# RG-LRU gates through tanh, and a second convolution staging buffer, in a two-layer decoder trunk

### What does this kernel compute?

```python
def rglru_mixer(x, conv_buf, h0, w_in, conv_w, conv_b, w_a, b_a, w_i, b_i, lam, w_out):
    gate_br, xb = jnp.split(x @ w_in, 2, axis=-1)            # 1024 -> 2 x 1280
    gate_br = jax.nn.gelu(gate_br, approximate=True)
    xp = jnp.concatenate([conv_buf, xb], axis=1)
    xc = conv_b + sum(conv_w[j] * xp[:, j:j + T] for j in range(4))
    r = sigmoid(einsum(xcb, w_a) + b_a)                      # 8 blocks of 160
    i = sigmoid(einsum(xcb, w_i) + b_i)
    log_a = -LRU_C * r * softplus(-lam)
    a = exp(log_a)
    u = sqrt(-expm1(2.0 * log_a)) * (i * xc)
    h_t = a_t * h_{t-1} + u_t                                # a scan over time
    y = (gate_br * hs) @ w_out
```

### What does the change do?

Sigmoid is written as 0.5 + 0.5 tanh(x/2): the gate evictions compute Tanh with halved bias and scale 0.5, and the constants 0.5 and 1 that are left go into the bias and scale of the two Exp and into two VectorE operations, which turn from tensor_tensor into scalar_tensor_tensor. Three small constant tables are made at the start. The staging tile gets a second buffer, which lies in the LayerNorm's scratch `lns`, and the chunks take the two in turn.

```diff
+        fw.op("dve", ... pder_t[:, 116:126] = 0.5 * b_a
+        fw.op("dve", ... pder_t[:, 126:136] = 0.5 * b_i
+        fw.op("dve", ... pder_t[:, 136:146] = 0.5 * pder_t[:, 96:106]
...
-            xp = [arena.alloc([XPW], F32) for _ in range(1)]
+            xp = [arena.alloc([XPW], F32), lns_t[:, :, :].rearrange("p a b -> p (a b)")[:, 0:XPW]]
...
-            xp_b = [fw.abuf(f"xp{i}") for i in range(1)]
+            xp_b = [(fw.abuf("xp0"),), (lns_b[0], lns_b[1], lns_b[2])]
...
-                    xpt, xpb = xp[0], xp_b[0]
+                    xpt, xpbs = xp[F % 2], xp_b[F % 2]
...
                     fw.op("dve", lambda e, xpt=xpt, F=F: e.tensor_copy(out=xpt[:, 0:3], in_=cc_t[:, F, :]),
-                          reads=(cc_b,), writes=(xpb,))
-                    fw.dma(xps[:, :, 0:3], sconv_d[:, F, g * SG:(g + 1) * SG, :], xpb, write=True)
+                          reads=(cc_b,), writes=xpbs)
+                    fw.dma(xps[:, :, 0:3], sconv_d[:, F, g * SG:(g + 1) * SG, :], xpbs[0], write=True, extra=xpbs[1:])
...
-                            out=r_t[:, c0:c0 + n], in_=pr[:, 0:n], func=AF.Sigmoid, bias=PT("b_a", F, F + 1), scale=1.0),
-                            reads=(prb, ptab_b), writes=(tmb[0],))
+                            out=r_t[:, c0:c0 + n], in_=pr[:, 0:n], func=AF.Tanh, bias=pder_t[:, 116 + F:117 + F], scale=0.5),
+                            reads=(prb, pder_b), writes=(tmb[0],))
...
-                            out=i_t[:, c0:c0 + n], in_=pi_[:, 0:n], func=AF.Sigmoid, bias=PT("b_i", F, F + 1), scale=1.0),
-                            reads=(pib, ptab_b), writes=(tmb[1],))
+                            out=i_t[:, c0:c0 + n], in_=pi_[:, 0:n], func=AF.Tanh, bias=pder_t[:, 126 + F:127 + F], scale=0.5),
+                            reads=(pib, pder_b), writes=(tmb[1],))
...
-                    ... e.activation(out=a2_t[:, :], in_=r_t[:, :], func=AF.Exp, scale=c2F),
+                    ... e.activation(out=a2_t[:, :], in_=r_t[:, :], func=AF.Exp, scale=cF, bias=cF),
-                    ... e.activation(out=r_t[:, :], in_=r_t[:, :], func=AF.Exp, scale=cF),
+                    ... e.activation(out=r_t[:, :], in_=r_t[:, :], func=AF.Exp, scale=chF, bias=chF),
...
-                    ... e.tensor_tensor(out=i_t[:, :], in0=i_t[:, :], in1=xc[:, fo, :], op=ALU.mult),
+                    ... e.scalar_tensor_tensor(out=i_t[:, :], in0=i_t[:, :], scalar=1.0, in1=xc[:, fo, :],
+                                               op0=ALU.add, op1=ALU.mult),
-                    ... e.tensor_tensor(out=i_t[:, :], in0=i_t[:, :], in1=a2_t[:, :], op=ALU.mult),
+                    ... e.scalar_tensor_tensor(out=i_t[:, :], in0=i_t[:, :], scalar=0.5, in1=a2_t[:, :],
+                                               op0=ALU.mult, op1=ALU.mult),
```

More of the change, by code:

```diff
@@ L471, in build_program @@
         ptab_t = sb("ptab", [128, PT_W], F32)
-        pder_t = sb("pder", [128, 48 + 48 + 10 + 10], F32)
+        pder_t = sb("pder", [128, 48 + 48 + 10 + 10 + 30], F32)
         ident_t = sb("ident", [128, 128], BF16)
@@ L573, in build_program @@
                                                scalar2=None, op0=ALU.mult), reads=(pder_b,), writes=(pder_b,))
+        fw.op("dve", lambda e: e.tensor_scalar(out=pder_t[:, 116:126], in0=PT("b_a"), scalar1=0.5, scalar2=None, op0=ALU.mult),
+              reads=(ptab_b,), writes=(pder_b,))
+        fw.op("dve", lambda e: e.tensor_scalar(out=pder_t[:, 126:136], in0=PT("b_i"), scalar1=0.5, scalar2=None, op0=ALU.mult),
+              reads=(ptab_b,), writes=(pder_b,))
+        fw.op("dve", lambda e: e.tensor_scalar(out=pder_t[:, 136:146], in0=pder_t[:, 96:106], scalar1=0.5, scalar2=None, op0=ALU.mult),
+              reads=(pder_b,), writes=(pder_b,))
         fw.op("dve", lambda e: e.memset(s32_t[:], 0.0), writes=tuple(s32_b))
@@ L1065, in rglru @@
                             fw.op("act", lambda e, pg=pg, n=n, c0=c0, xpt=xpt: e.activation(
-                                out=xpt[:, 3 + c0:3 + c0 + n], in_=pg[:, 0:n], func=AF.Copy), reads=(pgb,), writes=(xpb,))
+                                out=xpt[:, 3 + c0:3 + c0 + n], in_=pg[:, 0:n], func=AF.Copy), reads=(pgb,), writes=xpbs)
                         else:
@@ L1069, in rglru @@
                                 out=xps[:, :, 3:7], in_=pg[:, 0:SCOL].rearrange("p (b t) -> p b t", b=SG), func=AF.Copy),
-                                reads=(pgb,), writes=(xpb,))
+                                reads=(pgb,), writes=xpbs)
                     cw = lambda j, F=F: PT("conv_w", j * 10 + F, j * 10 + F + 1)
@@ L1076, in rglru @@
                             out=dst, in_=src_of(3), func=AF.Identity, bias=cbias, scale=cw(3)),
-                            reads=(xpb, ptab_b), writes=(xc_b[fc],))
+                            reads=xpbs + (ptab_b,), writes=(xc_b[fc],))
                         for j in (2, 1, 0):
@@ L1080, in rglru @@
                                 out=dst, in0=src_of(j), scalar=cw(j), in1=dst, op0=ALU.mult, op1=ALU.add),
-                                reads=(xpb, ptab_b, xc_b[fc]), writes=(xc_b[fc],))
+                                reads=xpbs + (ptab_b, xc_b[fc]), writes=(xc_b[fc],))
                     fw.op("act", lambda e, fc=fc: e.activation(out=xcb[:, fc, :], in_=xc[:, fc, :], func=AF.Copy),
@@ L1084, in rglru @@
                     fw.op("dve", lambda e, xpt=xpt, F=F: e.tensor_copy(out=cc_t[:, F, :], in_=xpt[:, PG:PG + 3]),
-                          reads=(xpb,), writes=(cc_b,))
+                          reads=xpbs, writes=(cc_b,))
                     fw.op("dve", lambda e, xps=xps, F=F: e.tensor_copy(out=cvs[:, F, :, :], in_=xps[:, :, 4:7]),
-                          reads=(xpb,), writes=(cvs_b,))
+                          reads=xpbs, writes=(cvs_b,))
                 fw.tag = "rec.lru"
@@ L1109, in rglru @@
                         fw.op("act", lambda e, pr=pr, n=n, c0=c0, r_t=r_t, F=F: e.activation(
-                            out=r_t[:, c0:c0 + n], in_=pr[:, 0:n], func=AF.Sigmoid, bias=PT("b_a", F, F + 1), scale=1.0),
-                            reads=(prb, ptab_b), writes=(tmb[0],))
+                            out=r_t[:, c0:c0 + n], in_=pr[:, 0:n], func=AF.Tanh, bias=pder_t[:, 116 + F:117 + F], scale=0.5),
+                            reads=(prb, pder_b), writes=(tmb[0],))
                         fw.op("act", lambda e, pi_=pi_, n=n, c0=c0, i_t=i_t, F=F: e.activation(
-                            out=i_t[:, c0:c0 + n], in_=pi_[:, 0:n], func=AF.Sigmoid, bias=PT("b_i", F, F + 1), scale=1.0),
-                            reads=(pib, ptab_b), writes=(tmb[1],))
+                            out=i_t[:, c0:c0 + n], in_=pi_[:, 0:n], func=AF.Tanh, bias=pder_t[:, 126 + F:127 + F], scale=0.5),
+                            reads=(pib, pder_b), writes=(tmb[1],))
                     cF = pder_t[:, 96 + F:97 + F]
                     c2F = pder_t[:, 106 + F:107 + F]
-                    fw.op("act", lambda e, r_t=r_t, a2_t=a2_t, c2F=c2F: e.activation(out=a2_t[:, :], in_=r_t[:, :], func=AF.Exp, scale=c2F),
+                    chF = pder_t[:, 136 + F:137 + F]
+                    fw.op("act", lambda e, r_t=r_t, a2_t=a2_t, cF=cF: e.activation(out=a2_t[:, :], in_=r_t[:, :], func=AF.Exp, scale=cF, bias=cF),
                           reads=(tmb[0], pder_b), writes=(tmb[2],))
-                    fw.op("act", lambda e, r_t=r_t, cF=cF: e.activation(out=r_t[:, :], in_=r_t[:, :], func=AF.Exp, scale=cF),
+                    fw.op("act", lambda e, r_t=r_t, chF=chF: e.activation(out=r_t[:, :], in_=r_t[:, :], func=AF.Exp, scale=chF, bias=chF),
                           reads=(tmb[0], pder_b), writes=(tmb[0],))
@@ L1123, in rglru @@
                           reads=(tmb[2], ctab_b), writes=(tmb[2],))
-                    fw.op("dve", lambda e, i_t=i_t, fo=fo: e.tensor_tensor(out=i_t[:, :], in0=i_t[:, :], in1=xc[:, fo, :], op=ALU.mult),
+                    fw.op("dve", lambda e, i_t=i_t, fo=fo: e.scalar_tensor_tensor(out=i_t[:, :], in0=i_t[:, :], scalar=1.0, in1=xc[:, fo, :],
+                                                                                 op0=ALU.add, op1=ALU.mult),
                           reads=(tmb[1], xc_b[fo]), writes=(tmb[1],))
-                    fw.op("dve", lambda e, i_t=i_t, a2_t=a2_t: e.tensor_tensor(out=i_t[:, :], in0=i_t[:, :], in1=a2_t[:, :], op=ALU.mult),
+                    fw.op("dve", lambda e, i_t=i_t, a2_t=a2_t: e.scalar_tensor_tensor(out=i_t[:, :], in0=i_t[:, :], scalar=0.5, in1=a2_t[:, :],
+                                                                                     op0=ALU.mult, op1=ALU.mult),
                           reads=(tmb[1], tmb[2]), writes=(tmb[1],))
```

### Where does the old version spend its time?

One profiled execution on the slowest core, in us unless ns is written; L12 is line 12 of the kernel. 1 busy time (PEld: TensorE's weight loads), 2 busy tenths in 40 slices (PEclk: granted clock), 3 DMA queues, 4 the chain that ended last, 5 costly groups with the idle time before them and its releaser, 6 DMA issues.

```text
span 4471.2 us, 58628 instructions; the slowest of 8 cores (4450.4 to 4471.2 us)
## 1 busy us (share of the span) xinstructions
PE 3358.3 (75%) x19904; PEld 1580.0 (35%) x19904; DVE 1669.7 (37%) x3049; ACT 1508.1 (34%) x2085; POOL 633.6 (14%) x506
## 2 busy tenths in 40 slices
PE   7976756759979945569769667657599798556796
PEld 3433322324434422234334333223244344222343
DVE  1144354452142245541311443544521422455413
ACT  2233333333132155532232333333321321555322
POOL 2101210201111111111021012102011111111110
PEclk9986767869989977789989878668699899777898
DMA  6421442234323312223263214422343233123232
GB/s 189 131 91 39 145 148 70 84 104 160 123 95 140 107 49 62 83 104 125 74 209 122 92 56 143 151 90 71 118 151 137 99 127 100 49 68 96 104 131 78
DMA packets 151844, 482.61 MB, mean 108 GB/s; under 512 B 43520, under 2 KB 43648, under 8 KB 122624
## 3 DMA queue, kind: packets, MB, share of 16 engines
q1 hardware_dynamic: 151552, 478.85, 31.8%
HBM read 434.15 MB, written 44.65 MB: 107 GB/s over the span
## 4 chain that ended last, share of the span: by engine, by line
PE 62%; DVE 16%; ACT 8%; DMA 5%; issue 5%; POOL 1%; DVEq 0%; SPq 0%; ACTq 0%; POOLq 0%
PE ps L589 61%; DMA s_arena<-sret 3%; DVE s_xa L627 2%; DVE s_xa L624 2%; DVE s_arena L1079 2%; DVE s_arena L926 2%; ACT s_xb L634 2%; DVE s_s L869 1%; DVE s_lns L616 1%; DVE s_arena L1128 1%; DVE s_arena L980 1%; DMA s_stg<-f1in 1%; DMA s_arena<-sconvT 1%; PE ps L972 1%; ACT s_arena L908 1%
## 5 line engine op out<-in xcount | busy, mean ns | idle before, releaser
L589 PE MATMUL ps<-s_xb,s_wb 128*128 128x512 bf16 (+1 forms) x10944 | 1732.1, 318 | 437.3 <-ACT s_xb L634 175.3
L589 PEld LDWEIGHTS ps<-s_xb,s_wb 128*128 128x128 bf16 x10944 | 818.8, 98 | 1351.3 <-issue 533.0
L589 PE MATMUL ps<-s_arena,s_wb 128*128 128x512 bf16 (+1 forms) x5784 | 949.4, 324 | 224.4 <-ACT s_arena L1109 94.0
L541 POOL CAST s_wb<-s_stg 128x2048 bf16<-128x2048 f32 (+5 forms) x336 | 479.0, 1431 | 3593.3 <-PE ps L589 1590.0
L589 PEld LDWEIGHTS ps<-s_arena,s_wb 128*128 128x128 bf16 x5784 | 438.6, 99 | 734.1 <-issue 317.6
L679 DVE TENSOR_TENSOR s_arena<-ps,s_arena 128x512 bf16<-128x512 f32 x528 | 260.7, 521 | 1049.3 <-PE ps L589 960.2
L677 ACT ACTIVATE s_arena<-ps 128x512 bf16<-128x512 f32 x528 | 244.1, 463 | 894.6 <-PE ps L589 887.7
L538 ACT CAST s_wb<-s_stg 128x2048 bf16<-128x2048 f32 (+2 forms) x176 | 255.4, 1453 | 634.8 <-PE ps L589 476.6
L694 DVE SCALAR_TENSOR_TENSOR s_xa<-ps,s_xa 128x512 f32<-128x512 f32 (+1 forms) x192 | 94.8, 522 | 546.0 <-PE ps L589 546.0
L589 PE MATMUL ps<-s_arena 128*128 128x512 bf16 (+3 forms) x592 | 213.5, 489 | 62.3 <-DVE s_arena L885 60.8
L634 ACT ACTIVATE s_xb<-s_xa,s_ptab 128x512 bf16<-128x512 f32 (+1 forms) x240 | 162.1, 679 | 135.6 <-DVE s_xa L627 115.7
(11 more groups left out here) (95 smaller groups left out, 2113.6 us busy)
## 6 DMA issues: line engine op xcount, KB each, us to landing
s_stg<-f1in SPq DMA_DIRECT2D x88, 1024.0 KB, 5.9
s_stg<-f2in SPq DMA_DIRECT2D x88, 1024.0 KB, 6.1
s_stg<-retin SPq DMA_DIRECT2D x48, 1024.0 KB, 6.0
s_stg<-f1out SPq DMA_DIRECT2D x64, 704.0 KB, 5.4
s_stg<-f2out SPq DMA_DIRECT2D x64, 704.0 KB, 5.0
s_arena<-sret SPq DMA_DIRECT2D x64, 512.0 KB, 6.1
ret_s<-s_arena SPq DMA_DIRECT2D x64, 512.0 KB, 4.5
s_stg<-recin SPq DMA_DIRECT2D x40, 512.0 KB, 3.7
```

Source lines behind the costliest of these rows:

```text
L541: fw.op(ce, lambda e, o=wb_t[w][:, 0:nelem], a=stg_t[s][:, 0:nelem]: e.tensor_copy(out=o, in_=a), reads=(stg_b[s],), writes=(wb_b[w],))
L589: ins = e.matmul(out_ap, l, r, start=(i == 0), stop=(i == n - 1))
```

### How long did it take before?

| what | before |
|---|---|
| timed executions | 4473.06 and 4622.57 us |
| the profiled execution's own time | 4472.75 us |
| its span, slowest core (all cores 4450.4 to 4471.2) | 4471.2 us |
| TensorE busy | 3358.3 us (75%) |
| VectorE busy | 1669.7 us (37%) |
| ScalarE busy | 1508.1 us (34%) |
| GpSimd busy | 633.6 us (14%) |
| chain that ended last | PE 62%, DVE 16%, ACT 8%, DMA 5%, issue 5% |

### Did it help?

The edit hardly moved the run time (-0.32%).

The change makes the kernel faster by a third of a per cent: the ratio of the time after to the time before is 0.9968, with a 95% interval of 0.9958 to 0.9977. The medians of all timed executions are 4462.31 us (18) and 4479.13 us (17); some executions of each kernel were disturbed and ran longer, and the ratios leave those out. The profiled execution spans 4459.0 us, against 4471.2 before.

What follows compares the result with a forecast made beforehand. TensorE was taken to hold most of the time, with ScalarE and VectorE pacing the RG-LRU parts changed. Per group, 8.5 us less 2 left about 6.5, 13 in both: 4473 to about 4460 us, range 4440 to 4480.

Steps and rivals of the forecast that it cites:

- The convolution gains nothing: RG-LRU convolution: the second staging tile removes no link of copy, DMA and eviction, the copy being last in VectorE's stream; no gain.
- Tanh shares a set with Exp: LRU tiles: one of three 1.28 us table loads a tile goes, so ScalarE needs 9.08 us instead of 10.36.
- The wait that VectorE could give back: LRU tiles: of VectorE's 13.2 us wait for the square root in a group's ten tiles, about 8.5 us comes back.
- The dearer VectorE operations: LRU tiles: two operations a tile become scalar_tensor_tensor, about 0.1 us dearer each, costing 2 us a group.
- VectorE then sets the tiles' pace: LRU tiles: after the change VectorE, no longer ScalarE, determines the time from tile to tile; no separate size given.
- The sum: Both groups of LRU tiles: 8.5 us less 2 leaves about 6.5 us a group, 13 us in both, 0.3%.

### Why was the prediction right, and which terms were mis-sized?

**The main cause.** Written through tanh, the gates need two table loads in a tile of the LRU where the sigmoid needed three, and ScalarE, which had no idle time there, goes from 10.36 to 9.17 us a tile. With the load brought back by one Sigmoid among the evictions, ScalarE took 10.55 us a tile and the kernel 1.0003 times the time before (0.9992 to 1.0014); without that load the same kernel takes 0.9968. ScalarE is thus 1.19 us a tile faster, but a half of five tiles gains only 2.8 us, because VectorE soon becomes the slower engine: it waits for the square root in the four first tiles alone, where it had waited in 13 of 20. The Trainium skill lists tanh in the set of exp and also in that of sigmoid ("ScalarE: Activation LUTs", the section on table sets). The traces agree: 40 loads in the 20 tiles after the change, 60 before.

**The convolution gains nothing: right, but for about 1 us that stays open.** The prediction said that the copy of the carried columns stands last in VectorE's stream and leads the chain of copy, DMA and eviction, so that a second tile takes no link away. With the second tile alone the kernel took 1.0003 times the time before (0.9992 to 1.0013). With two tiles and the copy and DMA of the next chunk put ahead of the taps it took 0.9925 times (0.9912 to 0.9939), so the place of the copy and its DMA is what keeps the second tile from helping.

**Tanh shares a set with Exp: right.** ScalarE's pace was forecast as 9.08 us, the old pace less one load. It is 9.17: the two Exp, which now take a bias column beside the scale column, went from 1175 to 1267 ns each, and the load took 1.38 us of a tile (10.55 less 9.17). That is a little more than its own 1.28: without the load, Exp starts 0.06 us before the eviction ahead of it has ended; with it, the load starts 0.02 us after that eviction and Exp 0.01 us after the load. The Trainium skill gives about 93 ns for each operand that is such a column ("ScalarE: Activation LUTs", "What ACT_TABLE_LOAD costs"); the trace agrees with 92. The same section of the Trainium skill puts every switch of sets at 2.66 us with a drain; here the measurement differs and decides, and it says 1.38.

**The wait that VectorE could give back: mis-sized.** VectorE waited 13.2 us for the square root in the ten tiles of the first group. I took 8.5 us a group to come back, 1.28 from each of its two first tiles (one in a half) and 5.9 from the other eight, "most of what they wait". The step from the last chunk's first tap to the first scan did get shorter by 1.28 us. But of the 13.2 us the two first tiles held 4.98 each, and that wait stayed (5.17 after): a first tile gains because its gates come without a table load (the wait for them went from 5.24 to 3.82 us). So the eight others had only 3.2 to give, and the steps between scans gave 1.53 a half, 3.1 a group, the dearer VectorE operations already taken off. I had read a mean over ten tiles as if it were spread evenly. In some tiles nothing was left to give, because VectorE was already the slower engine: while GpSimd cast two weight tiles, two of VectorE's operations on 8 columns, 0.17 us elsewhere, took 1.17 and 1.09 us, and that tile went from 10.92 to 11.03 us while the two behind it went from 9.79 and 10.36 to 9.11 and 9.46. That the casts cause it was read from the overlap and not tested by a run. The Trainium skill states that a VectorE operation with two inputs in SBUF and a GpSimd operation that reads SBUF lock each other out ("SBUF — State Buffer", on the two sides of the memory), which fits.

**The dearer VectorE operations: mis-sized the other way.** I charged 2 us a group for two fused operations a tile, from a row of another form of the operation. They take 1252 and 1298 ns over all 20 tiles against 1254 and 1261 before, 0.4 us a group, and nearly all of that is two of the 20 that ran 1.48 and 1.84 us.

**VectorE then sets the tiles' pace: right.** After the change it waits for the square root in no tile but the first of a half. A tile without casts takes VectorE 9.11 us from scan to scan, and ScalarE 9.17 from load to load, so the two engines are nearly level; a tile in which GpSimd casts weights took 11.03 us.

**The sum.** Forecast: 8.5 less 2, twice, 13 us. Shown by the traces: 2.8 us a half in the LRU, four times, 11 us, and about 1 us in the handovers that the runs do not resolve; the profiled spans differ by 12.2 us. The mechanism was right, but that the sum came out so near is in part luck: the two errors were of opposite sign and nearly made each other up.

### What carries over to other kernels?

Count the table loads of a loop by set: a function that an algebraic rewrite moves into the set of its neighbour saves a whole load in each turn, and here that was worth more than it cost in extra operands. The second buffer here helped only once the operations that fill it stood early enough in their engines' program order; ask what the first of them waits behind, and move it, before looking at the buffer. And split a group's idle time by instance before spending it: a few first tiles can hold three quarters of it.

### What did the runs show that I had not expected?

A second per-partition operand of an Exp of 1056 columns costs 92 ns (1175 to 1267 ns). A scalar_tensor_tensor of 1056 fp32 columns costs what a tensor_tensor does (1252 against 1254 ns on average). Tanh runs behind GELU without a table load: the first tile of each half has no load until Exp. An operation of 8 columns on VectorE, 0.17 us by itself, took up to 1.17 us while GpSimd cast weights.
